# GpSimd issues two u gathers and then two v gathers where it issued them by turns

**Trace summary.** One profiled execution on the slowest core, in us unless ns is written; L12 is line 12 of the kernel. 1 busy time (PEld: TensorE's weight loads), 2 busy tenths in 40 slices (PEclk: granted clock), 3 DMA queues, 4 the chain that ended last, 5 costly groups with the idle time before them and its releaser, 6 DMA issues.

```text
span 3200.4 us, 33079 instructions
## 1 busy us (share of the span) xinstructions
PE 2408.2 (75%) x10304; PEld 1216.9 (38%) x10304; DVE 2148.2 (67%) x5776; ACT 837.3 (26%) x2617; POOL 2043.1 (64%) x2052
## 2 busy tenths in 40 slices
PE   8868889868898767866876678766986588775555
PEld 6655445534455423332333233332433233331111
DVE  2577555885558847587667867587667867587442
ACT  5323323333233333111321123111321133111111
POOL 0036776667666667666776677666776666666775
PEclk9979999988999879977998799988998889988889
DMA  9479999999999999999999999999999999999999
GB/s 314 144 252 366 385 378 389 387 362 396 365 401 384 358 381 409 407 405 403 405 408 402 398 404 404 407 400 397 400 400 405 407 389 370 407 406 388 409 409 344
DMA packets 388558, 1219.80 MB, mean 381 GB/s; under 512 B 43809, under 2 KB 84769, under 8 KB 388385
## 3 DMA queue, kind: packets, MB, share of 16 engines
q0 software_dynamic: 294912, 1073.87, 85.9%
q1 hardware_dynamic: 89056, 143.43, 12.5%
q10 hardware_dynamic: 4416, 0.40, 0.1%
HBM read 1209.68 MB, written 7.86 MB: 380 GB/s over the span
## 4 chain that ended last, share of the span: by engine, by line
PE 43%; DMA 20%; issue 14%; DVE 11%; POOL 10%; ACT 2%; SPq 0%; DVEq 0%; POOLq 0%; ACTq 0%
PE psum L902 19%; DMA big<-in_peer_v,big 10%; PE psum L733 9%; DMA big<-in_peer_u,big 7%; POOL big L667 5%; POOL big L678 5%; PE psum L777 4%; DVE big L1419 4%; DMA big<-in_w_in 4%; PE psum L811 3%; PE psum L867 3%; PE psum L834 2%; PE psum L793 2%; DVE big L1232 0%; DVE big L1350 0%
## 5 line engine op out<-in xcount | busy, mean ns | idle before, releaser
L902 PE MATMUL psum<-big 128*64 128x512 f32 x4096 | 1197.7, 712 | 621.5 <-issue 609.1
L667 POOL DMA_INDIRECT big<-in_peer_u,big x1024 | 1037.9, 1014 | 684.6 <-DVE big L1419 304.9
L678 POOL DMA_INDIRECT big<-in_peer_v,big x1024 | 1005.1, 982 | 461.6 <-issue 266.8
L1419 DVE CUSTOM_DVE_ANT_0 big<-big,psum 128x1024 f32<-128x1024 f32 x714 | 864.4, 1218 | 380.5 <-DMA big<-in_peer_u,big 376.2
L902 PEld LDWEIGHTS psum<-big 128*64 128x64 f32 x4096 | 310.6, 154 | 1229.9 <-issue 1218.0
L1048 ACT ACTIVATE big<-big 128x64 f32<-128x64 f32 x1024 | 293.8, 338 | 825.5 <-PE psum L902 825.5
L1419 DVE CUSTOM_DVE_ANT_0 big<-big 128x1024 f32<-128x1024 f32 x310 | 372.2, 1219 | 58.8 <-DMA big<-in_peer_u,big 57.1
L1232 DVE CUSTOM_DVE_ANT_0 big<-psum,big 128x512 f32<-128x512 f32 (+3 forms) x192 | 110.7, 577 | 270.8 <-PE psum L777 266.8
L867 PEld LDWEIGHTS psum<-big 128*128 128x128 f32 x2048 | 253.3, 201 | 90.7 <-issue 78.4
L867 PE MATMUL psum<-big 128*128 128x128 f32 x2048 | 271.0, 288 | 8.9 <-ACT big L1116 8.9
L733 PE MATMUL psum<-big 128*128 128x256 f32 x960 | 237.2, 399 | 26.0 <-DMA big<-in_w_in 24.7
(11 more groups left out here) (132 smaller groups left out, 1902.9 us busy)
## 6 DMA issues: line engine op xcount, KB each, us to landing
big<-in_w_peer_q SPq DMA_DIRECT2D x128, 512.0 KB, 8.3
big<-in_w_in SPq DMA_DIRECT2D x24, 1024.0 KB, 11.1
big<-in_peer_u,big POOLq DMA_INDIRECT x1024, 8.7
big<-in_peer_v,big POOLq DMA_INDIRECT x1024, 8.8
big<-in_w_in SPq DMA_DIRECT2D x48, 256.0 KB, 10.7
big<-in_w_out SPq DMA_DIRECT2D x2, 4096.0 KB, 23.2
big<-in_w_out SPq DMA_DIRECT2D x16, 512.0 KB, 7.0
V<-in_x SPq DMA_DIRECT2D x8, 512.0 KB, 12.2
```

The lines of the kernel that those rows point to most:

```text
L667: nc.gpsimd.indirect_dma_start(out=u_ring[:, g % RU, :], out_offset=None, in_=peer_u, in_offset=bass.IndirectOffsetOnAxis(ap=idx[:, t % 2, ...
L678: nc.gpsimd.indirect_dma_start(out=v_ring[:, g % RV, :], out_offset=None, in_=peer_v, in_offset=bass.IndirectOffsetOnAxis(ap=idx_v[:, t % ...
L902: last = nc.tensor.matmul(pAcc[half_rows(c), n, :], sel[:, (g + c) % RD, :], v_ring[:, (g + c) % RV, n * COLS:(n + 1) * COLS], start=False ...
L1419: v.tensor_tensor_reduce(out=row_, in0=row_, in1=hn_ps if g >= MOVE_PICK else hn[:, t % 2, :], scale=1.0, scalar=0.0, op0=ALU.mult, op1=AL ...
```

**Timings so far.**

- time, median of 3: 3200.49 us
- profiled execution: its own time / its span: 3202.6 us / 3200.4 us
- busy: PE, DVE, ACT, POOL: 2408.2 (75%), 2148.2 (67%), 837.3 (26%), 2043.1 (64%) us
- moved by DMA: 1219.80 MB, mean 381 GB/s
- queue of the gathers (q0): 294912 packets, 1073.87 MB, 85.9% of 16 engines' span
- main hardware queue (q1): 89056 packets, 143.43 MB, 12.5%
- u gather L667: count, mean on GpSimd, median to landing: 1024, 1014 ns, 8.7 us (4.2 to 18.5)
- v gather L678: count, mean on GpSimd, median to landing: 1024, 982 ns, 8.8 us
- chain that ended last, by engine: PE 43%, DMA 20%, issue 14%, DVE 11%, POOL 10%, ACT 2%

**Reference program.**

```python
xn = rms_norm(h, attn_norm_g)
proj = xn @ w_in                      # q, k, v of both attentions
h = h + concat[norm(dilated(qa, ka, va)), norm(diff(qb, kb, vb))] @ w_out
hn = rms_norm(h, ffn_norm_g)
# PEER, per token: 8 heads, two times top-16 of 128 sub-keys, top-16 of the 256 sums
idx   = e1 * 128 + e2                 # 128 expert numbers for each token
gates = softmax(top)
u = peer_u[idx]; v = peer_v[idx]      # 128 rows of 1024 floats each, per token
act = gelu(einsum('cd,chkd->chk', hn, u)) * gates
h = h + einsum('chk,chkd->cd', act, v)
```

**Change tried.** The loop on GpSimd goes by pairs of picks. The order of issue was u(g), v(g-24), u(g+1), v(g-23); it becomes u(g), u(g+1), v(g-24), v(g-23). The gathers, their waits, the rings and the other engines' programs are the same.

```diff
-            for g in range(SEQ + LAG):
+            for g in range(0, SEQ + LAG, PAIR):
                 if g < SEQ:
                     gather_u(g)
+                    gather_u(g + 1)
                 if g >= LAG:
                     gather_v(g - LAG)
+                    gather_v(g + 1 - LAG)
```

**Predicted.** It took the DMA engines as the bound where the change acts. Opposite shifts in GpSimd's waits were to leave 0 to 5 us either way, with no measurable change likeliest: 3199 us, range 3182 to 3222.

**Effect.** The edit hardly moved the run time (+0.45%).

The changed kernel takes 3217.19 us (median of 10 runs, 3210.21 to 3221.91) where the kernel before, run beside it, takes 3202.62 us (3191.89 to 3206.32). The ratio is 1.0045 with a 95% interval of 1.0034 to 1.0056: slower, by 14.6 us. The profiled execution of the changed kernel spans 3214.4 us, 14.0 us more than that of before. In the changed kernel the dot products are L1421 and the matmuls of the v rows L904.

A forecast was written before the change was run, and what follows sets the result against it.

The forecast's parts named there:

- bound by its DMA engines where the change acts: In both stretches of 350 us the DMA share is full (1.01 and 1.02), at 392 and 403 GB/s.
- the u ring to lose as much slack as the v ring gains: Buffer rings: u(g+1) wants the dot product of g-4 one issue sooner; the even v gather asks for its buffer later.
- GpSimd's waits for the dot products to grow and those for TensorE to shrink: On GpSimd: from 304.9 us for DVE and 192.7 us for PE, the first grows, the second shrinks, some tens each.
- The step that failed: With some six gathers under way, waits averaging 1.3 and 1.1 us leave DMA queues filled; 0 to 5 us either way.
- The way to the slower side: Where VectorE selects experts, the even v gather stands behind the u wait: adds 30 to 50 us; chance of slower 0.25.
- earlier odd u rows win one or two us back: In DVE's waits for data, u rows gathered 1.24 us earlier may win back one or two us.

**Why the prediction was wrong: the waits it saw coming do not cancel.**

The main cause is lost slack in the ring of u buffers: the change issues the odd u gather of a pair one issue (1.24 us) sooner, when its buffer in the ring of five is often not yet free, and puts both v gathers behind that wait. Which of these two parts costs how much was not separated. GpSimd's waits for the dot products grew from 304.9 to 472.1 us, its waits for TensorE shrank only from 192.7 to 50.5 us, fewer gathers were under way, and the kernel took 3217.19 us instead of 3202.62, ratio 1.0045 (1.0034 to 1.0056).

- It took the kernel as bound by its DMA engines where the change acts. The bytes were the same in all kernels, so a lower rate and a longer time are one fact: 403 to 401 GB/s in the stretch from 1750 to 2100 us, and 394 in a kernel that waited more and took 3262.92 us. A DMA share of 1.01 or 1.02 was read as full. But the share read 1.00 to 1.02 in all of these kernels, also in that one, 2% slower. It is a mean over packets' times and does not tell how near the queues are to running short. The rate did: one core moved 409 GB/s in several slices of 80 us, and the two stretches of the kernel before had 392 and 403. On what the limit is, the Trainium skill, "DMA: Bandwidth & Descriptors", section "Where 436 GB/s comes from", gives about 358 GB/s, half of an HBM stack's 716, as what binds a core's loads from HBM, and 435 GB/s as the fabric's ceiling. The trace of this kernel, which runs on one core, does not stay within the first: 409 GB/s. It stays below the second.
- It expected the u ring to lose as much slack as the v ring gains, GpSimd's waits for the dot products to grow and those for TensorE to shrink by some tens of us each. The direction was right and the size was far off, 167.2 and 142.2 us. The slack lost and the slack won are both 1.24 us, but the two rings did not need it alike.
- The step that failed: that waits of this kind do not empty the DMA queues, so that their sum on the path is 0 to 5 us either way. The two changes of wait differ by 25.0 us, and 14.6 us of time were lost. The prediction took the means, some six gathers under way and 1.3 us a wait. But at most three were under way for 269 us of the kernel before already, and for 302 us after, and single waits are much longer than the mean: the second u gather of one pair waited 4.56 us. The loss is spread: nearly all of it builds up between 775 and 2440 us. How thin the reserve is was shown by a kernel that kept the order by turns and only let the even u gather wait for the odd one's buffer too: 3262.92 us, ratio 1.0197 (1.0173 to 1.0221).
- The way to the slower side that it named, the even v gather now standing behind a u wait that it used to slip out ahead of, fits what happened. Its condition was met (the odd u gathers wait 279 us, before 101), and its price of 30 to 50 us was two to three and a half times too high. It took some 148 us of issue held back (half of 239 waits, 1.24 us each) and let a fifth to a third reach the DMA engines; measured, the waits for both rings together grew by 25.0 us and 14.6 us of time were lost. By these figures it should have had the greater chance.
- It hoped that earlier odd u rows win one or two us back in VectorE's waits for data. VectorE's waits for u rows went from 433.3 to 429.7 us, 3.6 us; nothing that could make up for the rest.

Ruled out is that two gathers of one table in a row are served less well. With the pairs kept but turned by one pick, u(g), v, v, u(g+1), the kernel took 3192.65 us, ratio 0.9976 (0.9960 to 0.9991). With a sixth u buffer (and one weight buffer less) the changed order took 3200.99 us and the order by turns 3197.43, 0.11% apart, with an interval (0.9996 to 1.0026) that reaches over 1. So the loss belongs to the ring's slack. Nor do TensorE's longer waits for v rows go with the loss: by the trace its matmuls and weight loads waited 875.6 us for v rows before, 1298.5 in the change, and 1197.4 in the kernel in which the pairs were turned, which is the fastest of all. Most of that growth comes with pairs of v gathers and costs nothing; the last 101 us this comparison does not clear.

What stays open: why the turned pairs beat even the kernel before. In them the second u gather also waits ahead of two v gathers (415.5 us of waits for dot products), so it is not the length of that wait that tells them from the change; the v pair hangs on the dot product of pick g-5 instead of g-4, and there are fewer stretches with at most three gathers under way (233 us; counted from the start of the instruction it is 101, against 100 before). That this is what wins 0.24% was not tried by itself. In the profiled execution the turned pairs were already 11.1 us ahead of the kernel before at 775 us and won nothing after that; so the pick g-5 can explain why they do not lose as the change does, and the lead itself comes from the first part of the kernel, by what is not shown. Adding a wait for the odd u gather's buffer ahead of the even v gather, with the order kept, gave 3213.89 us, but a wait that never holds in the same place gave 3209.77, so only 0.16% (0.00 to 0.31%) of that run speaks for the cause.

**What to carry to other kernels.**

When one engine issues for two rings in a fixed order, write down for each gather which use of a buffer it waits for and what stands behind it, and keep the gathers that have their buffers ahead of those that may not; here one issue of slack less for every second u gather, with both v gathers behind it, cost 0.45%, and one pick less for the even u gathers, with all four gathers behind the wait, cost 2%. A full DMA share does not mean that issue may be late: look at the time to landing, or count the transfers under way, and at how long they are few rather than at their mean. An order that groups and one that alternates can each be good: place them by the waits, and time the rotations of the same sequence.

**What the runs showed of the hardware.**

In the kernel before, a v gather on GpSimd that carries one wait starts 0.22 us after TensorE's release (median of 169 gathers whose release came after the gather ahead had ended), a u gather 0.26 us after VectorE's (216 gathers). With a second wait the compiler puts a semaphore instruction of its own ahead: the kernel with an added, never-holding wait ahead of the even v gather has 33576 instructions instead of 33079. Where that instruction has really waited, the v gather starts 0.72 us after the release (median of 69 gathers, chosen in the same way); where it has not, it runs while the gather before it is still being issued, and the idle time stays 0.305 us. The trace of that kernel where the even v gather waited:

```profile
1151.59 0.94 POOL L667 DMA_INDIRECT big<-in_peer_u,big  x1 [0.30 <-issue]
1155.22 0.93 POOL L678 DMA_INDIRECT big<-in_peer_v,big  x1 [2.69 <-DVE big L1421]
```

The idle time there is put down to VectorE, but the wait for the dot product had nothing to hold: what the semaphore instruction held for was TensorE, and the label follows the gather's own wait. That the kernel became 0.30% slower (0.15 to 0.46%) goes with 0.50 us more at each real wait; 69 times 0.50 us are some 35 us of later issue, which need not all reach the end. That this is the cause of the 0.30% was not shown: the profiled execution, in which these waits were read, took 3199.46 us, no longer than the kernel before. The Trainium skill, "Perfetto Trace Analysis", section "Identifying Dependency Chains", says that an instruction that waits on several engines may have EventSemaphore instructions with the further conditions put ahead of it; the 497 added instructions agree.
